# The mixer of an attention and mixture-of-experts block: modulation chunks read as 8 KB rows and partly summed on VectorE, features in four blocks, split weights four deep

**Profiler page.** How to read it: one execution, slowest core, us unless ns; L and a number is a source line. 1 busy time by engine, 2 the same in 40 slices (tenths; PEclk the granted TensorE clock), 3 DMA queues, 4 the chain that set the end, 5 groups by cost and what they waited for, 6 DMA issues and landing times.

```text
span 1670.7 us, 27032 instructions
## 1 busy us (share of the span) xinstructions
PE 1186.4 (71%) x11254; PEld 801.1 (48%) x11254; DVE 552.8 (33%) x920; ACT 320.5 (19%) x472; POOL 21.2 (1%) x37
## 2 busy tenths in 40 slices
PE   4789999999899999867554655556465555655645
PEld 2458888899899777843221222222222222222212
DVE  1024444544343455543232322323222132322314
ACT  2033334443343443120000000000000000000001
POOL 2000000000000000200000000000000000000000
PEclk9669999999999998698788887878888787888877
DMA  9999888989889944078999999999999999999994
GB/s 332 344 348 337 289 267 231 328 287 335 292 291 339 337 152 151 1 302 371 430 427 428 429 429 427 428 430 428 428 429 429 427 428 429 429 427 428 430 426 176
DMA packets 208486, 588.11 MB, mean 352 GB/s; under 512 B 18602, under 2 KB 174378, under 8 KB 183210
## 3 DMA queue, kind: packets, MB, share of 16 engines
q1 hardware_dynamic: 206960, 586.04, 91.0%
q10 hardware_dynamic: 1476, 1.33, 0.2%
HBM read 585.12 MB, written 2.23 MB: 352 GB/s over the span
## 4 chain that ended last, share of the span: by engine, by line
PE 45%; DMA 42%; DVE 4%; SPq 3%; issue 3%; ACT 1%; ACTq 0%; DVEq 0%
DMA ring<-in_w 38%; PE bank L529 23%; PE bank L746 12%; DMA ring<-in_w_ada 4%; PE bank L515 4%; SPq L364 3%; PE bank L496 1%; PE bank L762 1%; PE bank L703 1%; DVE w_lo L1098 1%; ACT w_hi L865 1%; PE bank L806 0%; DVE xs L1435 0%; PE bank L502 0%; PE bank L792 0%
## 5 line engine op out<-in xcount | busy, mean ns | idle before, releaser
L746 PE MATMUL bank<-ring,c_route 128*32 128x256 f32 x4096 | 315.1, 475 | 252.4 <-DMA ring<-in_w 224.1
L746 PEld LDWEIGHTS bank<-ring,c_route 128*32 128x32 f32 x4096 | 164.8, 136 | 424.6 <-issue 379.6
L1435 DVE TENSOR_TENSOR xs<-xs,bank 128x512 f32<-128x512 f32 x256 | 158.7, 681 | 456.7 <-PE bank L806 456.7
L1098 DVE TENSOR_TENSOR w_lo<-ring,w_hi 128x1024 fp32r<-128x1024 f32 x144 | 176.3, 1225 | 246.4 <-ACT w_hi L865 246.3
L865 ACT CAST w_hi<-ring 128x1024 fp32r<-128x1024 f32 x144 | 150.9, 1048 | 253.5 <-PE bank L529 250.6
L1038 ACT ACTIVATE buf_a<-bank 64x256 f32<-64x256 f32 x32 | 12.1, 377 | 815.3 <-PE bank L746 815.3
L529 PE MATMUL bank<-h_hi,w_hi 128*128 128x256 f32 x512 | 148.3, 290 | 8.9 <-issue 4.3
L792 PE MATMUL bank<-ring,buf_a 128*32 128x512 f32 x1024 | 124.2, 604 | 35.3 <-DMA ring<-in_w 22.1
L529 PE MATMUL bank<-h_lo,w_hi 128*128 128x256 f32 x512 | 146.5, 286 | 0.0
L529 PE MATMUL bank<-h_hi,w_lo 128*128 128x256 f32 x512 | 146.4, 286 | 0.0
L515 PE MATMUL bank<-ring,c_route 128*32 128x256 f32 x1536 | 111.7, 441 | 26.6 <-DMA ring<-in_w_ada 25.7
(11 more groups left out here) (241 smaller groups left out, 1106.1 us busy)
## 6 DMA issues: line engine op xcount, KB each, us to landing
ring<-in_w SPq DMA_DIRECT2D x192, 2048.0 KB, 23.0
ring<-in_w_ada SPq DMA_DIRECT2D x48, 2048.0 KB, 14.4
ring<-in_w_in SPq DMA_DIRECT2D x28, 2048.0 KB, 11.2
ring<-in_w_out SPq DMA_DIRECT2D x8, 2048.0 KB, 11.1
buf_a<-in_x SPq DMA_DIRECT2D x1, 2048.0 KB, 7.5
xs<-in_x SPq DMA_DIRECT2D x1, 2048.0 KB, 11.5
out<-buf_g SPq DMA_DIRECT2D x4, 512.0 KB, 2.7
buf_mr<-in_norm_final_w ACTq DMA_DIRECT2D x1, 1024.0 KB, 11.9
```

What stands on the lines that cost most here:

```text
L746: last = mm(h_ps[g:g + CAP, 0:DE // 2], xe[:, 8 * hf + k, :], w[m][:, k, f * (DE // 2):(f + 1) * (DE // 2)], start=hf == 0 and k == 0, sto ...
L1098: v.tensor_tensor(w_lo[:, qr % 2, :], quarter(n, qr), w_hi[:, qr % 2, :], ALU.subtract).then_inc(w_lo_ready, 1)
L1435: last = v.tensor_tensor(piece, piece, ps[(2 * j + half) % len(ps)][:, :], ALU.add)
```

**Timings so far.**

| what | value |
|---|---|
| three executions | 1668.99, 1671.71, 1672.43 us |
| the profiled execution | 1673.42 us, span 1670.7 us |
| busy in the span: PE / DVE / ACT | 1186.4 / 552.8 / 320.5 us |
| 200 to 300 us: PE / DVE / ACT busy | 97.15 / 46.07 / 40.02 us, 265 GB/s |
| 300 to 400 us: PE / DVE / ACT busy | 97.75 / 43.79 / 40.49 us, 315 GB/s |
| 20 to 60 us: PE busy, traffic | 27.79 us, 343 GB/s |
| 600 to 640 us: PE / DVE busy | 39.25 / 19.90 us, 167 GB/s |
| traffic in the slices from 835 us on | mostly 427 to 430 GB/s |
| VectorE product of a PSUM tile and an SBUF tile, 128x512 | 684 ns each |

**Task.**

```python
mod = silu(c) @ w_ada + b_ada                     # w_ada 2048 x 12288
shift_m, scale_m, gate_m, shift_f, scale_f, gate_f = split(mod, 6)
h = rmsnorm(x, norm_mix_w) * (1 + scale_m) + shift_m
qa, ka, va, qr, kr, vr, gr = split(h @ w_in)      # w_in 2048 x 7168
attn = attention(qa, ka, va)                      # 8 heads of 128
ret  = retention(qr, kr, vr)                      # 4 heads of 256, chunks of 128
ret  = rmsnorm_per_head(ret) * ret_norm_w * silu(gr)
x = x + gate_m * (concat(attn, ret) @ w_out)      # w_out 2048 x 2048
h2 = rmsnorm(x, norm_ffn_w) * (1 + scale_f) + shift_f
x = x + gate_f * moe(h2)                          # 32 experts, 2 per token; w1, w3, w2
out = rmsnorm(x, norm_final_w)
```

**Patch.**

- A start chunk now holds two rows of all 2048 columns of one modulation vector per partition (8 KB pieces in place of 1 KB pieces), and TensorE accumulates into eight banks.
- The other 32 ada chunks have the same 8 KB form. VectorE multiplies each by silu(c) and adds it into one of two accumulators (`acc`), in four instructions of 1024 columns a chunk. TensorE then sums an accumulator over the partitions with a matrix of ones. Only two rows go through DRAM.
- The 2048 features are cut in four blocks of 512; a w_in chunk arrives as four transfers, and the modulated input, its split and the first chunk's quarters go block by block.
- `w_hi` and `w_lo` are four quarters deep. `w_lo` lies in slot 4 of the ring and `acc` in slot 5, so that the mixer's ring has four slots; the experts still use six.
- Loops of the mixer are unrolled. The attention and retention work of a group is placed between the quarters of later groups, and ScalarE alone copies the projections out. The order of the w_out units is changed so that those on attention's half come first.

```diff
+MIX = 4
+BLK = 4
+N_S = 16
...
+ADA_LAG = 6
+OUT_UNITS = ((0, 0), (1, 0), (0, 1), (1, 1), (2, 0), (2, 1), (3, 0), (3, 1))
+ADA_ORDER = (3, 4, 2, 5)
...
+def place_of_w(u):
+    return N_S + max(0, 2 * u - 1) if u <= N_ADA else N_S + N_ADA + u
+def place_of_ada(c):
+    return N_S + 2 + 2 * c
...
-        w_hi = in_place_of("w_hi", [P, 2, QUARTER], at_a)
-        w_lo = in_place_of("w_lo", [P, 2, QUARTER], at_a + 4 * 2 * QUARTER)
+        w_hi = in_place_of("w_hi", [P, 4, QUARTER], at_a)
+        w_lo = in_place_of("w_lo", [P, 4, QUARTER], at_ring + 4 * 4 * CH)
+        acc = [ring[:, 5, s * D:(s + 1) * D] for s in range(2)]
...
+            def slot_free(n):
+                old = n - MIX
+                if old < 0:
+                    return
+                if old < N_S:
+                    sp.wait_ge(start_used, old + 1)
+                elif old in w_at:
+                    sp.wait_ge(w_lo_ready, 4 * w_at[old] + 4)
+                else:
+                    sp.wait_ge(ada_done, 2 * (old - N_S - 2) + 4)
...
+            def ada(c_):
+                n = place_of_ada(c_)
+                slot_free(n)
+                s, j = ADA_ORDER[c_ // 8], c_ % 8
+                sp.dma_start(slot_2048(n), start_v[:, j, :, s * D:(s + 1) * D]).then_inc(arrived[n % MIX], 16)
+            def win(g):
+                n = place_of_w(g)
+                slot_free(n)
+                if g < 3 * PAIRS:
+                    col = 1024 * (g % 3) + CW * (g // 3)
+                else:
+                    r, m = divmod(g - 3 * PAIRS, 4)
+                    col = 3072 + 1024 * m + CW * r
+                for u in range(BLK):
+                    sp.dma_start(slot_cols(n)[:, 4 * u:4 * u + 4, :], win_v[u][:, :, col:col + CW]
+                                 ).then_inc(arrived[n % MIX], 16)
+            def wout(u):
+                n = place_of_w(u)
+                slot_free(n)
+                cc, hf = OUT_UNITS[u - G_IN]
+                sp.dma_start(slot_w_out(n), wout_v[:, 8 * hf:8 * hf + 8, cc * 512:(cc + 1) * 512]
...
+            win(0)
+            for u in range(1, G_IN):
+                win(u)
+                ada(u - 1)
...
+            def start_chunk(n):
+                await_chunk(pe, n)
+                s, j = n // 8, n % 8
+                w = slot_2048(n)
+                for kk in range(2):
+                    for q in range(4):
+                        g = 32 * ((q + 2 * kk + j) % 4)
+                        last = mm(banks[4 * s + q][g:g + 32, :], c_pad[:, 2 * j + kk, :], w[:, kk, q * 512:(q + 1) * 512],
+                                  start=j < 2, stop=j >= 6)
+                last.then_inc(start_used, 1)
...
+            def to_columns(s, u):
+                rows_k = (buf_m, buf_r)[s][:, u * 512:(u + 1) * 512].rearrange("r (p k) -> r k p", k=4)
+                for k in range(4):
+                    last = mm(banks[(4 + u) * s][:, 4 * u + k:4 * u + k + 1], rows_k[:, k, :], ones[:, 0:1], start=True, stop=True)
+                last.then_inc(cols_made, 1)
...
+            def transposed_quarter(t):
+                pair, qr = group_ps[(t // 4) % 2], t % 4
+                for h in range(2):
+                    for k in range(4):
+                        for pw, ph in PARTS:
+                            col = k * CW + h * P
+                            last = mm(pair[h][:, 0:T], W[pw][:, qr, col:col + P], H[ph][:, 4 * qr + k, :],
+                                      start=(qr, k, pw, ph) == (0, 0, 0, 0), stop=(qr, k, pw) == (3, 3, 1))
...
+            def mod_rows(s):
+                pe.wait_ge(ada_done, 32 * (s + 1))
+                wait(pe, rows_copied, s)
+                for q in range(4):
+                    last = mm(mod_row_ps[32 * q:32 * q + 32, :], ones[:, 0:32], acc[s][:, q * 512:(q + 1) * 512],
+                              start=True, stop=True)
+                last.then_inc(rows_ps, 1)
...
+            for t in range(QT):
+                pe.wait_ge(w_lo_ready, t + 1)
+                g = t // 4
+                if g == 0:
+                    pe.wait_ge(h_lo_ready, t + 1)
...
+                if g < 3 * PAIRS:
+                    (transposed_quarter if g % 3 < 2 else row_quarter)(t)
+                elif g < G_IN:
+                    (transposed_quarter if (g - 3 * PAIRS) % 4 < 2 else row_quarter)(t)
+                else:
+                    out_quarter(t)
+                if t < 12 * PAIRS + 4:
+                    attention_work(t)
+                if 12 * PAIRS <= t < W_C + 4:
+                    retention_work(t)
+                if t == 40:
+                    pe.wait_ge(pT1_ready, 3)
+                    mod_rows(0)
+                if t == 72:
+                    mod_rows(1)
+                if t == W_C + 6:
+                    pe.wait_ge(ada_done, 96)
+                    pe.wait_ge(ret_mix, RHEADS)
+                    pe.wait_ge(rows_copied, 2)
+                    for q in range(4):
+                        last = mm(turn_ps[q][:, :], ones[:], acc[0][:, q * 512:(q + 1) * 512], start=True, stop=True)
+                    last.then_inc(gm_ps, 1)
+                if t == W_C + 26:
+                    pe.wait_ge(ada_done, 4 * N_ADA)
+                    pe.wait_ge(gm_ready, 1)
+                    for q in range(QS):
+                        last = mm(turn_ps[0][CAP * q:CAP * (q + 1), :], ones[:, 0:CAP], acc[1][:, q * 512:(q + 1) * 512],
+                                  start=True, stop=True)
+                    last.then_inc(gf_ps, 1)
...
-            def ada(n, turns, par, copied, halves=(0, 1)):
-                if halves[0] == 0:
-                    await_chunk(pe, n, turns)
-                    wait(pe, ada_copied, copied)
-                w = slot_cols(n)
-                for k in range(8 * halves[0], 8 * halves[-1] + 8):
-                    g = 32 * (k % 4)
-                    last = mm(ada_ps[par][g:g + 32, 0:CW], c_pad[:, k, :], w[:, k, :],
-                              start=k < 4, stop=k >= K16 - 4)
-                if halves[-1] == 1:
-                    last.then_inc(chunk_used, 1)
...
-            def split_hi(n, turns, qr, x):
-                if qr == 0:
-                    await_chunk(act, n, turns)
-                wait(act, split_used, x + (qr - 1))
-                nc.scalar.copy(w_hi[:, qr % 2, :], quarter(n, qr)).then_inc(w_hi_ready, 1)
...
+            def split_hi(t):
+                u, qr = t // 4, t % 4
+                if qr == 0 or u < G_IN:
+                    await_chunk(act, place_of_w(u))
+                wait(act, split_used, t - 3)
+                nc.scalar.copy(w_hi[:, qr, :], quarter(place_of_w(u), qr)).then_inc(w_hi_ready, 1)
...
+            for u in range(BLK):
+                act.wait_ge(col_ready, u + 1)
+                for k in range(4 * u, 4 * u + 4):
+                    last = nc.scalar.activation(h_hi[:, k, :], xnT[:, k, :], ACT.Identity, bias=shift[:, k:k + 1],
                                                 scale=scale[:, k:k + 1])
...
+                last.then_inc(h_hi_ready, 1)
+                split_hi(u)
...
+            def group_out(g):
+                act.wait_ge(split_used, 4 * g + 4)
+                pair = group_ps[g % 2]
...
+            for u in range(BLK):
...
+                for k in range(4 * u, 4 * u + 4):
+                    last = v.tensor_scalar(h_tmp[:, k, :], xnT[:, k, :], scale[:, k:k + 1], shift[:, k:k + 1],
                                            ALU.mult, ALU.add)
...
+                v.tensor_tensor(h_lo[:, k4, :], h_tmp[:, k4, :], h_hi[:, k4, :], ALU.subtract).then_inc(h_lo_ready, 1)
...
+            def ada_part(j):
+                c_, part_ = divmod(j, 4)
+                s, kk, half = c_ // 8, part_ // 2, part_ % 2
+                n, k = place_of_ada(c_), 2 * (c_ % 8) + kk
+                if part_ == 0:
+                    await_chunk(dve, n)
+                if j in (64, 96):
+                    dve.wait_ge(rows_ps, j // 32 - 1)
+                cols = slice(half * 1024, (half + 1) * 1024)
+                sum_ = acc[s % 2][:, cols]
+                if k == 0:
+                    v.tensor_scalar(sum_, slot_2048(n)[:, kk, cols], c_act[:, k:k + 1], None,
+                                    ALU.mult).then_inc(ada_done, 1)
+                else:
+                    dve.wait_ge(ada_done, j - 1)
+                    v.scalar_tensor_tensor(out=sum_, in0=slot_2048(n)[:, kk, cols], scalar=c_act[:, k:k + 1], in1=sum_,
+                                           op0=ALU.mult, op1=ALU.add).then_inc(ada_done, 1)
...
+            for t in range(4, QT):
+                split_lo(t)
+                if ADA_LAG <= t < ADA_LAG + 4 * N_ADA:
+                    ada_part(t - ADA_LAG)
+                if t < 12 * PAIRS + 12:
+                    attention_work(t)
...
```

More of the change, by code:

```diff
@@ L63, with arrivals @@
 TRI = 384
[L64 to L70, removed]
+MIX = 4
+BLK = 4
+N_S = 16
+G_IN = 3 * PAIRS + 4 * RHEADS
+N_W = G_IN + 8
+N_ADA = 32
+QT = 4 * N_W
+W_C = 4 * G_IN
+ADA_LAG = 6
```

(197 more changed lines are left out.)

684 lines of the change are left out of this document (272 added, 412 removed).

**After the run.** Run time went down by 5.3%.

The kernel after took 1582.07 us (median of four executions, 1580.02 to 1587.06) against 1672.07 us (four executions, 1668.99 to 1673.72): a ratio of 0.9471, 95% interval 0.9447 to 0.9495, 90 us less. The profiled execution has a span of 1580.0 us (1670.7 before).

What follows compares the result with a forecast made beforehand. The prediction took TensorE to bound the projections. Savings of 69, 10, 19, 5 and 7 us made about 110, so 1560; 10 us set against VectorE and late transfers gave 1570 us, between 1548 and 1602.

Steps and rivals of the forecast that it cites:

- TensorE sets the pace of the projections: Projections, 123 to 555 us: TensorE paces them, a w_in chunk's 96 products taking 11.5 us with hardly a gap.
- A pair of attention heads in 38 us: Attention in the projections: a pair falls from 45.9 us to about 38, 8 us less, without later ada products on TensorE.
- A retention head 9.3 us shorter: Retention in the projections: a head of 59.0 us keeps four chunks, 46 us, and about 3.5 of its own work.
- 69 us, and 10 more from the four-deep split: Projections: pairs and retention heads save 69 us in all; the four-deep split wins back some 10 of waits between loops.
- The start loads 19 us shorter: Start: 36 MB of first chunks and x, ending at 108 us, take about 19 us less at 428 GB/s.
- From the last start chunk to the first product 5 us less, by the feature blocks: End of the start: the 15 us stretch before the first product shrinks by about 5 with features in blocks.
- The output product 7 us less: Output stage: it may lose 7 us of waiting for the split of the mixed rows.
- VectorE a near second, 10 us for that: Projections: 128 accumulations at 1225 ns bring VectorE near TensorE's 2.9 to 3.1 us a quarter; 10 us set aside.
- The rival: VectorE in the projections: an accumulation takes 2.45 us, a quarter about 4.1, total about 1705 us; any slower result had 0.03.
- The experts stay: Experts, behind the mixer: their 915 us do not change.

**Why the prediction was right.**

The forecast was 1570 us, 1548 to 1602; the measured 1582.07 us, 90 us less, lie inside. The main cause is that the 32 later ada chunks no longer take time in TensorE's full queue. A chunk cost it 1.86 us, 59.5 us in all; TensorE's work in the projections fell from 418.0 to 354.8 us, while its waits grew from 13.6 to 17.9. With that load put back into the kernel after for 26 chunks, and nothing else changed, the projections took 414.8 us in place of 372.7, and with all 32 it would be about 426 (an estimate, 11.2 us more) against 431.6 in the kernel before: some 53 of the 58.9 us that the projections gained.

- **TensorE sets the pace of the projections.** Held. Cutting those products to a quarter in the kernel before took 41.3 us off TensorE and gained 28.2; its waits grew by 10.6 us, and not those on the split. In the new structure 48.4 us put back cost 42.2. So the relief pays in either structure, and more in the new one; how much of that is due to the four-deep split, the four slots or the new order was not separated.
- **A pair of attention heads in 38 us.** This term was mis-sized: the transposes of the four pairs are at 150.1, 197.4, 238.4 and 281.3 us, so a pair takes 47.3, then 41.0 and 42.8 us. The forecast counted only TensorE's work, and took the order of the queues as free of waits. TensorE reaches the transposes of the probabilities before VectorE has made them, three quarters further on in its own queue, and waits 17.9 us over the four pairs. With the transposes two quarters later and the products with v three quarters later 3.4 us of waits were left, the same three distances were 44.4, 37.9 and 39.0 us, and the projections took 356.1 us instead of 372.7. The 3.4 us go back to a late w_in chunk: SyncE had issued ten small loads in front of it for 15 us. That is read from the chain of waits; no run moves these loads.
- **A retention head 9.3 us shorter.** From 59.0 to 49.1 us, 9.9 shorter, for two of the three heads measured. The head between them took 65.5 us before, with a wait of 4.3 us that the profile puts down to no engine, and 50.3 after.
- **69 us, and 10 more from the four-deep split.** Measured 58.9 us in all. The 10 us of waits were not won back: TensorE waited 13.6 us before and 17.9 after. Only with the transposes later did its waits fall to 3.4 us, 10.2 less than before. The shortfall of 20 us is in the main the 16.6 us of the pairs' order.
- **The start loads 19 us shorter.** The last start chunk is there at 90.9 us in place of 107.7: 16.9 us. With the chunks in 1 KB pieces again it was 108.1 us and the start 19.0 us longer, so the form of the loads alone does it. The traffic is about 348 GB/s with 1 KB pieces and 405 to 434 with 8 KB. The Trainium skill, DMA: Bandwidth & Descriptors, section "Why small descriptors are slow (HBM only)", gives a fixed overhead of about three cycles a packet beside one cycle for each 32 bytes; for 1 KB that would be 3 of 35 cycles, about 9%, an estimate from this one of the page's two mechanisms. The traces agree in the direction and show more, 17% between 348 and 420 GB/s, and they decide.
- **From the last start chunk to the first product 5 us less, by the feature blocks.** Wrong in sign: 17.3 us in place of 15.4. The chain of the kernel before, from its last start chunk on:

```profile
107.78 2.95 PE bank L515 x32
...
111.17 1.97 PE bank L593 x32
113.15 10.06 PE bank L496 x64
```

The turning of the rows to columns behind the last chunk took 1.97 us there, with 128x32 weights. In the kernel after it is 32 products too, but with 128x128 weights, and takes 7.63 us. The products behind it that only keep TensorE's clock up went from 10.06 to 7.02 us, which gives back 3 of the 5.7 us. The forecast had no term for the turning.
- **The output product 7 us less.** 3.4 us less. In that stage TensorE waited for the split 2.7 us before and 1.3 us after, so the 7 us of waiting were not there to lose.
- **VectorE a near second, 10 us for that.** An accumulation costs 1279 ns, close to the 1225 assumed, and VectorE still sits idle 65.3 us ahead of its splits between 165 and 481 us. It did not set the pace, but its place in the queue is what the transposes wait for. The rival, 2.45 us an accumulation and 1705 us in all, fails by the 1279 ns. The Trainium skill, VectorE: DVE Perf Modes, section "The TRN2 errata", has (N + 151) / 0.96 ns for a float32 tensor_tensor, 1224 ns for 1024 columns; the split measures 1223, so the trace agrees. Its section "The perf-mode tier table" has a float32 tensor_scalar at twice the elements per cycle of a float32 tensor_tensor. The first product of each vector, a tensor_scalar of 1024 columns, measures 748 ns against the split's 1223, so the trace agrees that it is faster, by 1.6 times for the whole instruction.
- **The experts stay.** In the first pair of traces the router and the experts were shorter, by 13.3 us together, where the forecast had no change. Traced again, the same kernel after took 106.8 us in the router where it had taken 97.6, with TensorE's granted clock at 0.50 (1.2 GHz) where it had been at 0.97 to 1.00, so the change doesn't fix these values. Whether it makes the short ones more frequent is open: all three traces with the code of the kernel before have 106.0 to 106.8 us in the router. The stages that the change rewrites account for 77 us. Most executions behind the two medians have no trace, so how much of the 90 us is luck can't be told closer.

The total came near partly by luck, because two misses met: the mixer gained 77 us where 110 were summed and 100 forecast, and 13 us came from stretches for which the forecast had no term. Without the 13 us the time would be about 1595 us (an estimate), still in the range but near its upper end.

**What to carry to other kernels.**

Work taken off an engine pays where that engine's queue is full, and only as far as the waits behind it allow: here 28 of 41 us in the old structure, 42 of 48 in the new one. When work is interleaved by hand into the queues of several engines, compare for each hand-over the place of the step that makes the data with the place of the step that uses it. The transposes stood three quarters ahead of the step that makes their input, and moving them two quarters, and what follows them two to three, gained 16.6 us. With few slots, look too at what is issued between two loads: ten small ones took 15 us of the queue in front of one chunk. Compare stages and not totals: a stretch that the change doesn't touch moved by 9 us between two traces of one kernel.

**What the runs showed of the hardware.**

- The same stretch of the router runs with the granted clock at 0.50 or at about 1.00, and then takes 106 to 107 us or 97.6 to 97.8 us. TensorE had been at 1.00 in the output product and then mostly idle: busy 1.30 us in 5 before the stretch at 0.50, and 0.44 us in 4 before the one that rose to 1.00. In the trace with the half clock it stayed at 0.50 although TensorE was busy through all of the 15 us that followed. The same kernel shows both.
- An accumulation of 1024 float32 columns with a scalar per partition (two tensors read) takes 1279 ns on VectorE, a float32 subtraction of two tensors of that size 1223 ns, and the product with the scalar alone 748 ns.
- Loads in 1 KB pieces ran at about 348 GB/s and loads in 8 KB pieces at 405 to 434 GB/s, in the same place of the same kernel.
- Products of 1 column with 128x128 float32 weights took 7.63 us for 32, at a granted clock that fell from 1.00 to about 0.56; those with 128x32 weights took 1.97 us for 32, at 0.50.
